# Earlier first product, moved routing work, last statistics and stores by token halves in a two-block transformer kernel

**Profiler page.** How to read it: one execution, slowest core, us unless ns; L and a number is a source line. 1 busy time by engine, 2 the same in 40 slices (tenths; PEclk the granted TensorE clock), 3 DMA queues, 4 the chain that set the end, 5 groups by cost and what they waited for, 6 DMA issues and landing times.

```text
span 2060.8 us, 23900 instructions
## 1 busy us (share of the span) xinstructions
PE 2017.3 (98%) x9546; PEld 1667.0 (81%) x9546; DVE 1584.8 (77%) x1549; ACT 1200.6 (58%) x1075; POOL 141.9 (7%) x172
## 2 busy tenths in 40 slices
PE   9999999999999999999999999999999999999996
PEld 7788888788888787887878888888888888888885
DVE  6887554788555786547779889888888988888897
ACT  5454443454444454433546777777777777777674
POOL 2511000601000101001001000000000000000100
PEclk9999999999999999999999999999999999999998
DMA  7456554425555446454449989898998989899994
GB/s 254 173 182 219 187 188 176 166 100 173 181 184 187 161 163 221 184 184 164 164 161 386 381 335 421 327 422 333 418 396 346 420 329 421 330 417 383 395 408 173
DMA packets 82851, 557.08 MB, mean 270 GB/s; under 512 B 9624, under 2 KB 9784, under 8 KB 19120
## 3 DMA queue, kind: packets, MB, share of 16 engines
q1 hardware_dynamic: 73952, 525.43, 66.1%
q0 software_dynamic: 8784, 30.06, 3.9%
HBM read 540.24 MB, written 15.22 MB: 270 GB/s over the span
## 4 chain that ended last, share of the span: by engine, by line
PE 88%; DVE 7%; DMA 2%; ACT 1%; issue 1%; SPq 0%; DVEq 0%; POOL 0%; ACTq 0%; POOLq 0%
PE bank L2763 14%; PE bank L2765 14%; PE bank L2764 14%; PE bank L2184 13%; PE bank L2186 13%; PE bank L2185 13%; DVE w_lo L1162 3%; PE bank L2258 2%; PE bank L2282 2%; DMA raw<-in_weights 1%; PE bank L2428 1%; ACT w_hi L760 1%; PE bank L2402 1%; PE bank L2644 0%; DVE x_lo L1200 0%
## 5 line engine op out<-in xcount | busy, mean ns | idle before, releaser
L1162 DVE TENSOR_TENSOR w_lo<-raw,w_hi 128x2048 fp32r<-128x2048 f32 x497 | 1131.3, 2314 | 214.4 <-ACT w_hi L760 213.7
L760 ACT ACTIVATE w_hi<-raw 128x2048 fp32r<-128x2048 f32 x497 | 926.7, 1911 | 142.1 <-PE bank L2186 86.9
L2184 PE MATMUL bank<-w_hi,x_hi 128*128 128x512 f32 x944 | 377.5, 400 | 7.0 <-DVE x_lo L1295 3.8
L2186 PE MATMUL bank<-w_lo,x_hi 128*128 128x512 f32 x944 | 369.5, 391 | 0.0
L2185 PE MATMUL bank<-w_hi,x_lo 128*128 128x512 f32 x944 | 368.5, 390 | 0.0
L2763 PE MATMUL bank<-w_hi,xe_hi 128*128 128x512 f32 x896 | 353.5, 395 | 3.5 <-DVE w_lo L1162 3.5
L2765 PE MATMUL bank<-w_lo,xe_hi 128*128 128x512 f32 x896 | 349.4, 390 | 0.0
L2764 PE MATMUL bank<-w_hi,xe_lo 128*128 128x512 f32 x896 | 348.9, 389 | 0.0
L2184 PEld LDWEIGHTS bank<-w_hi,x_hi 128*128 128x128 f32 x944 | 177.9, 188 | 45.4 <-issue 6.3
L2186 PEld LDWEIGHTS bank<-w_lo,x_hi 128*128 128x128 f32 x944 | 177.6, 188 | 38.3
L2185 PEld LDWEIGHTS bank<-w_hi,x_lo 128*128 128x128 f32 x944 | 177.9, 189 | 34.2
(11 more groups left out here) (350 smaller groups left out, 1763.1 us busy)
## 6 DMA issues: line engine op xcount, KB each, us to landing
raw<-in_weights SPq DMA_DIRECT2D x497, 1024.0 KB, 6.9
table<-ws_t POOLq DMA_DIRECT2D x32, 256.0 KB, 3.8
rows_in<-table POOLq DMA_DIRECT2D x7, 512.0 KB, 8.7
table<-rows_out POOLq DMA_DIRECT2D x7, 512.0 KB, 9.2
raw<-in_weights SPq DMA_DIRECT2D x8, 256.0 KB, 6.8
gmax_rows<-peaks POOLq DMA_DIRECT2D x4, 512.0 KB, 5.0
x<-in_x SPq DMA_DIRECT2D x2, 512.0 KB, 6.1
gb<-in_ln_mix_g POOLq DMA_DIRECT2D x2, 512.0 KB, 4.1
```

The lines of the kernel that those rows point to most:

```text
L760: act.activation(w_hi[splits.slot(body, step, k)][:, :], raw[slot][:, :], ACT.Copy).then_inc(*me.up(s.hi_made))
L1162: dve.tensor_tensor(w_lo[slot][:, :], raw[slot][:, :], w_hi[high][:, :].bitcast(F32), ALU.subtract)\
L2184: pe.matmul(out, hi[:, place, rows], w_hi[high][:, cols], start=first, stop=False)
L2186: mm = pe.matmul(out, hi[:, place, rows], w_lo[low][:, cols], start=False, stop=last)
```

**Old kernel.**

- median of 3: 2062.45 us (2062.28 to 2063.39)
- profiled execution: 2062.58 us, span 2060.8 us
- TensorE busy: 2017.3 us (98%)
- VectorE busy: 1584.8 us (77%)
- ScalarE busy: 1200.6 us (58%)
- chain that ended last: TensorE 88%, VectorE 7%, DMA 2%, ScalarE 1%, issue 1%
- granted TensorE clock: 0.996
- weights unit, issue to landing, median of 497: 6.9 us
- the 8 single slabs at the start, issue to landing: 6.2 to 6.9 us, the first issued at 2.00 us
- output store of 512 KB, issue to landing: 3.1 us
- ScalarE's waits for weights, 1110 to 2010 us: 43.7 us in 37 waits, longest 3.4 us

**Computes.**

```python
x = first_block(x, ...)              # layer 0 begins with rms_norm(x, norm1_g) @ w_in
x = second_block(x, ...)

def moe_swiglu(x, w_router, e_gate, e_up, e_down):
    logits = t @ w_router
    top_val, top_idx = lax.top_k(logits, 2)
    top_w = jax.nn.softmax(top_val, axis=-1)
    ...                               # gates[token, expert]
    for e in range(8):
        out = out + gates[:, e:e + 1] * swiglu(t, e_gate[e], e_up[e], e_down[e])

f = moe_swiglu(x, router_w[i], exp_w_gate[i], exp_w_up[i], exp_w_down[i])
x = layer_norm(ALPHA * x + f, ln_ffn_g[1], ln_ffn_b[1])      # the output
```

**Change tried.** There are five parts. `pc1` and `gw` get a semaphore each, and ScalarE waits for `gw` only ahead of `small_gates`. `places` and the scaling of `acc` go from the end of `route` into the first expert, behind its chunks 1 and 3. On ScalarE, VectorE and TensorE the load of the branch's register goes ahead of the last expert. In the last expert the statistics of `acc`'s first half and the last `add` go forward on VectorE, and TensorE does `scatter(1)` before `gather((1,))`. The output's second half of columns is stored in two pieces, one for each 128 tokens.

```diff
-    "params": (32, 192, 0, 0, 0, 0),
+    "gates_landed": (16, 0, 0, 0, 0, 0),
+    "params": (16, 192, 0, 0, 0, 0),
@@ SyncE, end
-            for half in range(2):
-                cols = slice(half * 512, half * 512 + 512)
-                sp.wait_ge(s.x_final.sem, half + 1)
-                sp.dma_start(t["out"][:, :, cols], x[:, :, cols]).then_inc(out_written, 16)
-            sp.wait_ge(out_written, 32)
+            sp.wait_ge(s.x_final.sem, TT)
+            sp.dma_start(t["out"][:, :, 0:512], x[:, :, 0:512]).then_inc(out_written, 16)
+            for tt in range(TT):
+                sp.wait_ge(s.x_final.sem, TT + tt + 1)
+                sp.dma_start(t["out"][:, tt, 512:1024], x[:, tt, 512:1024]).then_inc(out_written, 16)
+            sp.wait_ge(out_written, 48)
@@ GpSimd
-                pool.dma_start(gw[:, :], t["gw"][layer]).then_inc(*me.up(s.params, 16))
+                pool.dma_start(gw[:, :], t["gw"][layer]).then_inc(*me.up(s.gates_landed, 16))
@@ ScalarE, first block
-                act.wait_ge(*me.next(s.params, 16 * 2))
+                act.wait_ge(*me.next(s.params, 16))
...
+                act.wait_ge(*me.next(s.gates_landed, 16))
                 small_gates()
@@ ScalarE (VectorE and TensorE alike)
+            most = act.value_load(busiest[0:1, 0:1], min_val=0, max_val=S)
             expert(3, 0)
-            with act.If(act.value_load(busiest[0:1, 0:1], min_val=0, max_val=S) > P):
+            with act.If(most > P):
@@ VectorE, route
                 low_lead(2)
-                places()
-                for tt in range(TT):
-                    dve.tensor_scalar(acc[:, tt, :], x[:, tt, :], ALPHA, None, ALU.mult).then_inc(*me.up(s.acc_added))
@@ VectorE, expert, in the loop over chunks
                     if c:
                         low_four(he_hi[:, c - 1, :], he_lo[:, c - 1, :])
+                    if body == 2 and step == 0 and c == 1:
+                        places()
+                    if body == 2 and step == 0 and c == 3:
+                        for tt in range(TT):
+                            dve.tensor_scalar(acc[:, tt, :], x[:, tt, :], ALPHA, None, ALU.mult).then_inc(s.acc_scaled.sem, 1)
@@ VectorE, last expert
                 low_four(xe_hi[:, 0, :], xe_lo[:, 0, :])
+                dve.wait_ge(*me.at(s.acc_added, TT))
+                half_stats(acc, 0)
                 low_y(1)
+                add(1)
                 low_four(xe_hi[:, 1, :], xe_lo[:, 1, :])
                 low(EXPERT_UNITS + LEAD)
-                dve.wait_ge(*me.at(s.acc_added, TT))
-                half_stats(acc, 0)
-                add(1)
                 dve.wait_ge(*me.at(s.acc_added, 2 * TT))
@@ TensorE, last expert
+                scatter(1)
                 gather((1,))
-                scatter(1)
```

More of the change, by code:

```diff
@@ L274 @@
     "gw_low": (1, 2, 0, 0, 0, 0),
-    "dve_step": (47, 114, 0, 0, 0, 8),
+    "dve_step": (47, 109, 0, 0, 0, 8),
     "rs_in": (3, 12, 0, 0, 0, 1),
@@ L304 @@
     "combined": (0, 0, 0, 4, 0, 0),
-    "acc_added": (0, 2, 0, 4, 4, 0),
+    "acc_added": (0, 0, 0, 4, 4, 0),
     "sel_made": (0, 1, 0, 1, 1, 0),
@@ L1277, in layer_norm @@
                     for tt in range(TT):
-                        op = dve.scalar_tensor_tensor(out=x[:, tt, cols], in0=x[:, tt, cols], scalar=r[:, tt:tt + 1],
-                                                      in1=gb[:, 1, cols], op0=ALU.mult, op1=ALU.add)
-                    op.then_inc(ready, 1)
+                        dve.scalar_tensor_tensor(out=x[:, tt, cols], in0=x[:, tt, cols], scalar=r[:, tt:tt + 1],
+                                                 in1=gb[:, 1, cols], op0=ALU.mult, op1=ALU.add).then_inc(ready, 1)
             def add_chunk(c, kts, factor=1.0):
@@ L1526, in places, with settle @@
             def places():
+                settled = [0]
+                def settle(op):
+                    op.then_inc(s.place_step.sem, 1)
+                    settled[0] += 1
+                    dve.wait_ge(s.place_step.sem, settled[0])
                 chosen = small[:, 112:128].rearrange("p (t n) -> p n t", n=NE)[:, 0:2, :]
@@ L1536, in places @@
                                                       in1=place[:, tt, 0:NE], op0=ALU.is_equal, op1=ALU.mult)
-                link(op)
-                link(dve.tensor_reduce(turn, small[:, 64:96].rearrange("p (n e) -> p n e", e=NE), AX.X, ALU.add))
+                settle(op)
+                settle(dve.tensor_reduce(turn, small[:, 64:96].rearrange("p (n e) -> p n e", e=NE), AX.X, ALU.add))
                 dve.tensor_scalar(over, turn, float(P), float((NE - 1) * P), ALU.is_gt, ALU.mult)
                 dve.tensor_scalar(halves(kept), chosen, float(NE - 1), None, ALU.is_lt)
-                link(dve.scalar_tensor_tensor(out=halves(home), in0=chosen, scalar=float(P), in1=halves(turn),
+                settle(dve.scalar_tensor_tensor(out=halves(home), in0=chosen, scalar=float(P), in1=halves(turn),
                                               op0=ALU.mult, op1=ALU.add))
                 dve.scalar_tensor_tensor(out=home, in0=home, scalar=-1.0, in1=over, op0=ALU.add, op1=ALU.add)
-                link(dve.scalar_tensor_tensor(out=kept, in0=turn, scalar=float(P), in1=kept, op0=ALU.is_le, op1=ALU.mult))
+                settle(dve.scalar_tensor_tensor(out=kept, in0=turn, scalar=float(P), in1=kept, op0=ALU.is_le, op1=ALU.mult))
                 dve.tensor_copy(homes, home).then_inc(s.homes_known.sem, 1)
-                link(dve.tensor_tensor(shares, kept, small[:, 52:56], ALU.mult))
+                settle(dve.tensor_tensor(shares, kept, small[:, 52:56], ALU.mult))
             def combine(j):
@@ L1554, in combine @@
                 else:
-                    dve.wait_ge(*me.at(s.acc_added, 0))
+                    dve.wait_ge(s.acc_scaled.sem, TT)
                 dve.scalar_tensor_tensor(out=acc[:, tt, :], in0=rows_back[j % 2][:, :], scalar=shares[:, j:j + 1],
@@ L2157, in _ @@
                 expert(2, 0, step)
+            most = dve.value_load(busiest[0:1, 0:1], min_val=0, max_val=S)
             expert(3, NE, 0)
-            with dve.If(dve.value_load(busiest[0:1, 0:1], min_val=0, max_val=S) > P):
+            with dve.If(most > P):
                 with dve.Fori(0, NE) as step:
@@ L2798, in scatter @@
                     for tt in range(TT):
-                        pe.wait_ge(*me.at(s.acc_added, TT * (half - 1) + tt + 1))
+                        if half or body == 4:
+                            pe.wait_ge(*me.at(s.acc_added, TT * (half - 1) + tt + 1))
                         pe.matmul(bank[6 + tt][:, :], sel_t[:, tt, :], y_hi[:, half, :], start=True, stop=False)
@@ L2815, in expert @@
                     return
+                scatter(1)
                 gather((1,))
-                scatter(1)
             for step in range(NE - 1):
                 expert(2, step)
+            most = pe.value_load(busiest[0:1, 0:1], min_val=0, max_val=S)
             expert(3, 0)
-            with pe.If(pe.value_load(busiest[0:1, 0:1], min_val=0, max_val=S) > P):
+            with pe.If(most > P):
                 with pe.Fori(0, NE) as step:
```

**Outcome.** The edit hardly moved the run time (-0.17%).

The kernel after takes 2058.70 us, median of 16 (2057.46 to 2059.54), against 2062.07 us before (16 runs, 2061.52 to 2063.39). The ratio is 0.9983, 95% interval 0.9976 to 0.9990, so 3.4 us or 0.17% less, and at least 0.10% less. The profiled execution's span fell from 2060.8 to 2056.8 us, by 4.0 us.

The account below looks back on a forecast made before the run. TensorE, busy 98% of the span, was taken as the bound, leaving only gaps, start and tail: 0.7 + 0.3 - 0.5 + 1.2 = 1.7 us less, 2060.7 us, 8 times in 10 between 2058.2 and 2063.0.

Parts of the forecast that it names:

- 1.2 us on the tail: Behind the last product: register load off VectorE's path, little from the earlier add, and a smaller last store; together 1.2 us gained.
- 0.7 us for the start: At the start, ScalarE no longer waits for the gate weights; the first weight slab bounds next; 0.7 us gained.
- 0.3 us for the moved work: First expert: unit 3's gap goes, worth 1.6 us; stalls of 0.9 and 0.4 us come back; 0.3 us left.
- 0.5 us lost for a register load: TensorE ahead of the last expert: the load is new on the path and loses an estimated 0.5 us.
- taking the register load off the end: In the tail, VectorE loses the register load, about 0.6 us of 1.54 us of issue.
- the earlier `add`: In the last expert: gives little, as VectorE must still split the gathered rows, whose matmuls now follow the scatter.
- The store: At the end, the last store carries 256 KB instead of 512 KB, some 0.6 us less of 3.1 us to landing.
- The way to slower: Indirect writes behind places meet the weight stream, 5 us of transfers; 2065.7 us if TensorE waited for all of it.

Follow-up runs that it names:

- the start alone: The kernel before with only the small parameter loads signalling apart and ScalarE waiting for the gate weights just ahead of the gate product; 2061.19 us against 2061.95 us before.

**Why the kernel became 3.4 us faster, and where the prediction missed.**

The median fell from 2062.07 to 2058.70 us. The main cause is the tail behind the last product: VectorE's gap of 1.54 us ahead of the last statistics is gone, and the last store waits for 256 KB instead of 512 KB, 1.0 us. The start is worth some 0.3 to 0.5 us more, and moving `places` (the tokens' places in the experts' tables) and `acc` (the scaled tokens) out of the routing gained nothing that the traces show. That is 2.8 to 3.0 us; the interval of the measured gain is 2.1 to 4.9 us, and where a stretch of lowered clock fell may hold part of the rest.

The prediction was 1.7 us less, 2060.7 us: it saw the right places, and had half of the gain. It put 1.2 us on the tail, which gave 2.5 us. Its other terms (0.7 us for the start, 0.3 us for the moved work, 0.5 us lost for a register load) add up to 0.5 us, near what was measured there, but by luck: the second and the third were not there at all, and the first was too large.

**The tail's gap.** The prediction put 0.6 us on taking the register load off the end, and said that the earlier `add` (the last expert's rows added to `acc`) gives little as VectorE still has to split the gathered rows behind it. That step failed. From the start of `y_hi`, ScalarE's copy of the last product's result, to the second statistics it was 7.22 us before and 5.73 us after. With the register load put back at the branch it was 6.64 us, with the old order put back 6.31 us. The gap was the load (0.9 us) and, behind the last `add`, the program's wait for it with the branch (0.64 us), one behind the other. Now the load runs ahead of the last expert, and the last instruction of VectorE in front of the branch is not the `add`, for which the branch must wait, but the split of 0.69 us, for which it does not: the 0.64 us pass under it. With the load at the branch and the new order 0.85 us show, which is 1.54 less 0.69. The split does cost, as was said: it ends 5.78 us after `y_hi` started, where the `add` before ended after 5.68. The Trainium skill's "Advanced Engine Details and Errata", section "Control Flow Timing", gives about 108 ns for a compare-and-branch. The 0.64 us here also hold the wait for the `add`, so no run here shows that figure by itself.

What is left there was not tried. Between the `add`, which now ends at 2043.96 us, and the statistics at 2046.14 us VectorE waits 1.54 us for ScalarE's high part of the gathered rows and splits them for 0.69 us. Only the branch that is not taken reads these rows.

**The register load in mid-stream.** The prediction took off 0.5 us for it on TensorE. That step failed too: where the last expert begins, TensorE's shift against the kernel before changes by no more than 0.1 us, in kernels with the load there and in kernels without.

**The store.** The prediction took 0.6 us for 256 KB less. The mechanism was right and the term too small: a 256 KB store landed 2.1 us after its issue and a 512 KB one 3.1 us, and with the single store put back the end moved 1.0 us away from VectorE's last operation, from 2.5 to 3.5 us. The Trainium skill's "DMA: Bandwidth & Descriptors", section "Anatomy of one DMA — SWDGE (gpsimd) path", fits a fixed 2.0 us and 436 GB/s to transfers that GpSimd issues. Taken as an estimate for these two stores, that makes 0.6 us between the sizes and 2.6 us for the smaller; on SyncE's queue here it was 1.0 us, and 2.1 us for the smaller.

**The start.** The prediction gave 0.7 us for no longer waiting for the gate weights, as the next bound is the first weight slab. It is: ScalarE then waited 0.93 us for it, and the first product came 1.18 us sooner. But the term is smaller further on. The second half of `x` holds the next transposes, and at 26 us the gain was 0.35 to 0.67 us in the six kernels with this part (the changed one, the start alone, and four with another part put back). The changed kernel with the old start stood at 0.17 us there without it. With the start put back, the changed kernel still had 1.26 us of its 1.52 us when the last expert's products ended, and its median was 0.28 us higher. So the start is worth about 0.3 to 0.5 us.

**What looked like the start: the clock.** Each trace has a stretch of 3.4 us at 1.2 GHz between 40 and 80 us. In four kernels it began at 47 us (the changed one, the start alone, the single store, the start put back), in the kernel before and three others at 68 to 69 us. Those with the early stretch stand 1.20 to 1.63 us ahead of the kernel before at 85 us, the three with the late one 0.44 to 0.57 us. That is 1 us, because VectorE has a busy stretch at 60 to 70 us in which TensorE idles anyway (3.5 us waiting for one operation with the late stretch, 2.0 us with the early one). The late stretch began within 0.4 us of the end of that idle time of 3.5 us in all four kernels. The early one had no idle time ahead of it: it began 0.4 to 1.4 us behind 16 matmuls of 4x4 elements (43.96 to 45.90 us in the changed kernel), which the kernels with the late stretch ran too, at full clock. It came without the change at the start, so it is no part of what the start does; the profiled gain of 4.0 us holds it. Why it came early in four kernels was not found, nor how often it does in the timed runs. The Trainium skill's "TensorE: Matmul & The Clock Gate", section "What's actually happening", says that what the clock gate watches runs free and is not reset by a kernel's start; that would fit two places for one and the same start, but no run here shows the cause.

**The moved work.** The prediction said that the gap of 1.53 us in which TensorE waits for the first expert's unit 3 of weights goes, worth 1.6 us, and that stalls of 0.9 and 0.4 us come back in the chunks, which leaves 0.3 us. The waits were 0.94 and 0.36 us. The mechanism held, with nothing left of it: the shift (the start of the same instruction against the kernel before) went from -1.64 to -3.46 us, then to -2.29 and to -1.65 us, since each of the two new waits cost TensorE a quarter of a microsecond more than its idle time. With the work put back in the routing the kernel had the gap again and met no stall, and at 1144 us stood at -0.65 us, level with a kernel with the work moved and the half-clock stretch at the same place (-0.66 us). Its median was 0.5 us above the changed kernel's, which the later stretch in its trace can account for.

**The way to slower** (the indirect writes behind `places` meet the weight stream, 5 us if TensorE waited for all of it) did not come: they were issued from about 1111 us on, TensorE waited for weights in the experts for no more than 0.94 us at a time, and from 1144 us on the shift stayed within -1.52 and -1.74 us.

**What to carry to other kernels.**

Behind the last product everything is on the path, so look there for the sequencer's own work: load a branch's register long before the branch, and let an operation that the branch need not wait for run just ahead of it. Work that is moved from a seam into a loop gains nothing where the loop's slack is smaller than the work: here VectorE was ready some 0.6 us ahead of TensorE (a low part ready at 1114.6 and first needed at 1115.2 us before), and 1.8 us of small operations and 1.2 us of scaling cost together what they had saved. When a gain in a profile is near a microsecond, line up the same instruction in both traces and read the granted clock before giving it to the change.

**What the runs showed of the hardware.**

- A stretch of 3.4 us at 1.2 GHz came once between 40 and 80 us in every trace. It began at 47 us or at 68 to 69 us, in kernels whose first 40 us are the same program (the changed kernel and the one with the old order in the last expert). Late, it came within 0.4 us of the end of an idle time of TensorE of 3.5 us; where that idle time was only 2.0 us, none followed. Early, TensorE had been busy for over 10 us, 1.9 us of them with matmuls of 4x4 elements.
- Another one began at 402 to 404 us in every trace, 0.4 to 1.4 us behind the end of an idle time of TensorE of 3.5 us.
- A register load from SBUF cost 0.9 us where VectorE stood waiting for it, and nothing that can be seen (0.1 us or less) on TensorE between two experts.
- Halving a store from 512 to 256 KB took 1.0 us off its time to landing, of 3.1 us.
